# A hybrid decoder block on eight cores: the first output gate goes ahead of the last linear keys, with two more weight buffers

## The chip, the cores and the metric

One Trainium2 chip, eight NeuronCores, one program on all of them. The cores don't talk to each other. Each reads its own tokens and the whole stream of weights from HBM and writes 128 rows of the output. The time is the device time of one launch in microseconds, that of the slowest core; lower is better.

## The reference, cut to what matters

```python
h = rmsnorm(x, norm1_g)                       # x: (1, 1024, 1024), float32
aq, ak, av, gq, gk, gv, gr, glr, ga, gb = split(h @ w_in)
attn_out = dilated_attention_mixer(rope(aq), rope(ak), av)   # 3 groups x 4 heads
log_a = log_sigmoid(glr @ w_gate_lr + b_gate) / 16
o_gla = gla_chunked(gq, gk, gv, log_a)        # S_t = a_t S_{t-1} + k_t^T v_t ; o_t = q_t S_t
gla_out = rmsnorm(o_gla, gla_norm_g) * silu(gr)
mix = sigmoid(ga) * (attn_out @ w_branch_a) + sigmoid(gb) * (gla_out @ w_branch_b)
x = x + mix @ w_out
x = x + (silu(g) * u) @ w_ffn_down            # g, u = split(rmsnorm(x, norm2_g) @ w_ffn_in)
return rmsnorm(x, norm_f_g)
```

## The kernel before

**Units.** The weights come as a stream of 170 units of 128x1024 float32 (512 KB), in the order of `unit_plan`. For each unit SyncE (SP) issues one DMA into a slot (`raw`), ScalarE (ACT) rounds it to fp32r (`whi`, line 1007), VectorE (DVE) writes the remainder (`wlo`, line 1340), and TensorE (PE) makes three products of each tile (wlo with the high part of the activations, whi with the high part, whi with the low part), which together give nearly float32 accuracy. `token_unit` (lines 547 to 549) multiplies a unit by the core's own 128 tokens in six matmuls of 512 columns.

**Order.** Nothing is planned at run time: the four engines walk through hand-written programs, and each engine handles the units in the same order. `round_until(n)` on ACT and `split_until(n)` on DVE mean "treat every unit up to n, then go on". `ahead(name)` is `..._until(LAST[name] + 3)`. An engine that reaches such a call waits for the DMAs of those units before it does anything that stands behind it. The semaphore `multiplied` counts the units that PE has finished, `split` those that DVE has.

**Slots.** `slot_plan` gives each unit the slot that came free longest ago. Up to unit 59 there are six (`EARLY_SLOTS`), so the DMA of unit n waits until PE has finished unit n-6; from unit 60 (`LATE`, the first x unit) there are twelve, and from unit 79 fourteen. SP's queue is strictly in order.

**The stretch around the change**, in PE's order before: the linear keys of four heads, `gk0` to `gk3` (units 40 to 43, one unit for 48 matmuls of 512 columns, line 593); the output gate `gr0`, `gr1` (44 to 51); the branch gate `ga0`, `ga1` (52 to 59); then the eight pairs X and TV. `scores_times_x(c)` (X0 to X7, line 885, 24 matmuls) multiplies an x unit by the four heads' scores. ACT and DVE turn its result into `ah_hi` and `ah_lo` (lines 1248 and 1651), and `times_values(c)` (TV0 to TV7, line 898, 12 matmuls) multiplies these by the value weights. PE issues X0, X1, TV0, X2, TV1 and so on, and TV(c) waits for `ah_ready` c+1.

**The scores of a head.** `decayed(h)` is four small groups of matmuls (`decayed_part(h, 0)` to `(h, 3)`, lines 795 to 811) that stand between the matmuls of another unit; the last raises `at_done`. Then ACT rounds the scores (`round_scores`, lines 1184 and 1188) into `at_hi`, DVE masks them (`keep_causal`, line 1591) and writes `at_lo` (`split_scores`, lines 1597 and 1602). Before, head 2's stand in `gk3` and head 3's in `gr1`, one part behind each of its units.

**GpSimd (POOL)** multiplies the output gate by its gain (line 528) as soon as both halves of the gate are there.

The call that sets how far ACT and DVE go ahead of the X stage:

```python
LATE_AHEAD = 5
for c in range(KC):
    round_until(X_UNIT[c] + LATE_AHEAD)
    act.wait_ge(multiplied, X_UNIT[c] + 1)
    act.activation(ah_hi[c % 2][:, :, :], ...)
```

X_UNIT is 60, 61, 63, 67, 71, 75, 79, 81 and WV_UNIT 62, 64, 68, 72, 76, 80, 82, 83.

Of the kernel before, what the change touches and what calls it, by code (L numbers as in the profile page):

```python
# [30 lines left out]
P = 128  # L31
# [37 lines left out]
AHEAD = 3  # L69
LATE_AHEAD = 5  # L70
FFN_AHEAD = 4
# [7 lines left out]
def unit_plan():  # L79

    plan = []

    def add(name, parts):
        plan.extend((name, j) for j in range(parts))

    for name in ("k1", "gq", "v1", "q1", "k2", "q2", "v2", "q0", "k0", "v0"):
        add(name, 4)
    for h in range(HEADS):
        add(f"gk{h}", 1)
    for name in ("gr0", "gr1", "ga0", "ga1"):  # L90
        add(name, 4)
    plan.append(("x", 0))
    for c in range(KC):
        if c + 1 < KC:
            plan.append(("x", c + 1))
        plan.append(("wv", c))
        plan.extend(WITH_VALUES.get(c, ()))
    for name, parts in (("wa0", 2), ("wa1", 2), ("wb0", 4), ("wb1", 4)):
        add(name, parts)
    for name in ("wo", "in"):  # L100
        plan.extend((f"{name}{n}", j) for first in (0, 2) for n in range(2) for j in (first, first + 1))
    for f in range(2, FFN_STEPS + 2):
        if f < FFN_STEPS:
            add(f"in{f}", 4)
        add(f"down{f - 2}", 2)
    return plan
# [16 lines left out]
BORROWED_UNTIL = FIRST["v2"]  # L123
LOADED_BY = (*range(LAST_SLOTS), 6, 7, 8, 9)
LATEST = LAST["gb1"] + 1


def slot_plan():
# [40 lines left out]
def block_program(nc):  # L169
# [25 lines left out]
    with ExitStack() as ctx:  # L195
# [13 lines left out]

        slot_kb = [80 + 8 * s for s in range(EARLY_SLOTS)] + [160, 168, 176, 36, 44, 196, 64, 72, 16, 24, 48, 56]  # L210
        raw = [sb(f"raw{s}", kb, [P, UNIT]) for s, kb in enumerate(slot_kb)]
        wlo = [sb(f"wlo{s}", kb, [P, UNIT], F32R) for s, kb in enumerate(slot_kb)]
        whi = [sb(f"whi{s}", kb + 4, [P, UNIT], F32R) for s, kb in enumerate(slot_kb)]

# [5 lines left out]
        mask0 = sb("mask0", 153, [P, BAND])  # L220
        at_hi = sb("at_hi", 128, [P, KC, HEADS, P], F32R)
        at_lo = sb("at_lo", 144, [P, KC, HEADS, P], F32R)

# [223 lines left out]
        def _(pool):  # L447
# [48 lines left out]
            def level_keys(h):  # L496
# [10 lines left out]
                for blk in range(2):  # L507
# [26 lines left out]
        def _(pe):  # L534
# [279 lines left out]

            def decayed(h, first_k):

                return {first_k + part: lambda part=part: decayed_part(h, part) for part in range(4)}

# [39 lines left out]

            pe.wait_ge(gk_read, 2)
            gla_keys(3, decayed(2, 2))  # L860
            pe.wait_ge(z_read, HEADS)
            own("gr0", 0)
            for j in range(4):
                token_unit("gr1", j, bank(1), h3_hi[:, :, P:SUB], h3_lo[:, :, P:SUB])
                decayed_part(3, j)

            pe.wait_ge(gk_read, 3)
            own("ga0", 2)
            own("ga1", 3)


            def scores_times_x(c):
# [118 lines left out]
        def _(act):  # L991
# [188 lines left out]
            def round_scores(h):  # L1180

                act.wait_ge(at_done, h + 1)
                for t in range(4):
                    mm = act.activation(at_hi[:, t, h, :], ps[:, 6, t * P:(t + 1) * P], ACT.Copy, scale=rstd_sq[:, t:t + 1])
                mm.then_inc(at_rounded, 1)
                act.wait_ge(own_kept, h + 1)
                for t in range(4):
                    mm = act.activation(at_hi[:, 4 + t, h, :], at_own[:, t, :], ACT.Copy, scale=rstd_sq[:, 4 + t:5 + t])
                mm.then_inc(at_rounded, 1)
# [27 lines left out]
            soft_gate(3)  # L1217
            round_until(FIRST["gk1"] + GLA_AHEAD)
            round_scores(1)
            decays(3)  # L1220
            round_until(FIRST["gk2"] + GLA_AHEAD)
            round_scores(2)
            round_until(FIRST["gr0"] + 3)

            def output_gate(n):
                ahead(f"gr{n}")
                group_done(act, f"gr{n}")
# [94 lines left out]
        def _(dve):  # L1322
# [271 lines left out]
            def split_scores(h):  # L1594
                dve.wait_ge(at_rounded, 2 * h + 1)
                for t in range(4):
                    inst = dve.scalar_tensor_tensor(at_lo[:, t, h, :], ps[:, 6, t * P:(t + 1) * P], rstd_sq[:, t:t + 1],
                                                    at_hi[:, t, h, :].bitcast(F32), ALU.mult, ALU.subtract)
                inst.then_inc(at_ready, 1)
                dve.wait_ge(at_rounded, 2 * h + 2)  # L1600
                for t in range(4):
                    inst = dve.scalar_tensor_tensor(at_lo[:, 4 + t, h, :], at_own[:, t, :], rstd_sq[:, 4 + t:5 + t],
                                                    at_hi[:, 4 + t, h, :].bitcast(F32), ALU.mult, ALU.subtract)
                inst.then_inc(at_ready, 1)
# [40 lines left out]
            keep_causal(3)  # L1645
            split_scores(3)

            for c in range(KC):
                split_until(X_UNIT[c] + LATE_AHEAD)
                dve.wait_ge(ah_rounded, c + 1)  # L1650
# [220 lines left out]
```

## Time and profile before

| | |
|---|---|
| three timed executions | 463.9, 476.98, 478.48 us (median 476.98) |
| the profiled execution | 465.47 us; span of its slowest core (core 1) 463.4 us |
| spans of the eight cores | 451.7 to 463.4 us |
| busy on core 1 | PE 427.4 us (92%), DVE 329.0 (71%), ACT 294.1 (63%), POOL 39.4 (8%) |
| moved by DMA | 103.81 MB, mean 224 GB/s |
| longest chain on core 1 | PE 64%, DVE 21%, DMA 7%, ACT 4% of the span |

The span runs from the first to the last instruction of the profiled core; the execution's own time is 2.07 us longer. PE is busy nearly throughout, so what counts is where it is not, and where its granted clock is under full speed.

### The profile page before, as it was taken

The page shows a single profiled execution, that of the slowest core. Times are in us where ns is not written, and L with a number is a line of the kernel's source. Part 1 is how long each engine was busy: PE and PEld are TensorE (multiplying, and loading weights), DVE is VectorE, ACT ScalarE, POOL GpSimd, SP SyncE. Part 2 cuts the span into 40 slices and gives each one's busy share as a digit, 9 for nine tenths or more (in the row PEclk, how much of TensorE's full clock was granted, in tenths as well). Part 3 has the DMA queues.
Part 4 walks back from the last instruction along what each step waited for, and adds up shares of the span by engine and source line. Part 5 has one row for each costly group of instructions (what it writes and reads, how often), then busy time and mean ns, then how long its engine had stood idle before and what let it go on. Part 6 is the DMA issues. An engine that isn't in the chain of part 4 may idle for free.

```text
span 463.4 us, 5789 instructions; the slowest of 8 cores (451.7 to 463.4 us)
## 1 busy us (share of the span) xinstructions
PE 427.4 (92%) x2244; PEld 358.8 (77%) x2244; DVE 329.0 (71%) x435; ACT 294.1 (63%) x412; POOL 39.4 (8%) x44
## 2 busy tenths in 40 slices
PE   0979999799999999999996969999999999999994
PEld 0958998689977778888885858888867678888882
DVE  1669668971059596888459755565699999989974
ACT  3574677968920487384458554364867788687773
POOL 1100003503600000210012000000000000000000
PEclk9989999999999999999999988999999999999999
DMA  7999949956621120211098799869799899999961
GB/s 214 279 349 339 309 141 325 289 198 220 182 66 52 45 98 3 74 47 45 1 269 279 233 303 336 268 207 337 241 314 328 298 324 333 335 345 320 325 246 45
DMA packets 29371, 103.81 MB, mean 224 GB/s; under 512 B 3616, under 2 KB 3744, under 8 KB 29344
## 3 DMA queue, kind: packets, MB, share of 16 engines
q1 hardware_dynamic: 27504, 97.66, 64.3%
q10 hardware_dynamic: 1152, 4.19, 2.8%
q0 software_dynamic: 688, 1.58, 1.1%
q8 instruction: 18, 0.29, 0.3%
q14 instruction: 9, 0.07, 0.0%
HBM read 102.90 MB, written 0.52 MB: 223 GB/s over the span
## 4 chain that ended last, share of the span: by engine, by line
PE 64%; DVE 21%; DMA 7%; ACT 4%; SPq 2%; issue 1%; DVEq 0%; ACTq 0%
PE ps L593 17%; DVE wlo L1340 12%; DMA raw<-wstream 7%; PE ps L547 7%; PE ps L549 7%; PE ps L548 6%; PE ps L885 6%; PE ps L898 3%; PE ps L570 2%; PE ps L572 2%; PE ps L571 2%; PE ps L974 2%; PE ps L976 2%; PE ps L975 2%; ACT whi L1007 2%; PE ps L604 1%
## 5 line engine op out<-in xcount | busy, mean ns | idle before, releaser
L1340 DVE TENSOR_TENSOR wlo<-raw,whi 128x1024 fp32r<-128x1024 f32 x170 | 206.2, 1257 | 45.8 <-ACT whi L1007 45.3
L1007 ACT ACTIVATE whi<-raw 128x1024 fp32r<-128x1024 f32 x170 | 170.3, 1056 | 31.9 <-DMA raw<-wstream 29.8
L547 PE MATMUL ps<-wlo,h_hi 128*128 128x512 f32 x168 | 67.4, 401 | 10.3 <-DVE wlo L1340 10.3
L549 PE MATMUL ps<-whi,h_lo 128*128 128x512 f32 x168 | 66.1, 394 | 0.0
L548 PE MATMUL ps<-whi,h_hi 128*128 128x512 f32 x168 | 66.0, 393 | 0.0
L547 PEld LDWEIGHTS ps<-wlo,h_hi 128*128 128x128 f32 x168 | 31.8, 189 | 19.3 <-DVE wlo L1340 12.6
L549 PEld LDWEIGHTS ps<-whi,h_lo 128*128 128x128 f32 x168 | 31.8, 189 | 6.9
L593 PE MATMUL ps<-ht_lo,whi 128*128 128x512 f32 (+3 forms) x128 | 37.0, 370 | 0.0
L548 PEld LDWEIGHTS ps<-whi,h_hi 128*128 128x128 f32 x168 | 31.9, 190 | 5.9
L593 PE MATMUL ps<-ht_hi,whi 128*128 128x512 f32 (+3 forms) x128 | 35.3, 357 | 0.0
L593 PE MATMUL ps<-ht_hi,wlo 128*128 128x512 f32 (+3 forms) x128 | 35.2, 356 | 0.0
L467 POOL TENSOR_TENSOR ht_lo<-xt_raw,ht_hi 128x1024 fp32r<-128x1024 f32 x8 | 20.8, 2595 | 79.9 <-ACT ht_hi L1045 79.9
L593 PEld LDWEIGHTS ps<-ht_hi,whi 128*128 128x128 f32 x128 | 22.8, 188 | 3.4
L593 PEld LDWEIGHTS ps<-ht_hi,wlo 128*128 128x128 f32 x128 | 22.8, 188 | 3.4
L593 PEld LDWEIGHTS ps<-ht_lo,whi 128*128 128x128 f32 x128 | 21.5, 189 | 2.4 <-issue 0.2
L885 PE MATMUL ps<-at_hi,wlo 128*128 128x512 f32 (+1 forms) x64 | 23.2, 363 | 0.0
L885 PE MATMUL ps<-at_hi,whi 128*128 128x512 f32 (+1 forms) x64 | 23.2, 363 | 0.0
L885 PE MATMUL ps<-at_lo,whi 128*128 128x512 f32 (+1 forms) x64 | 23.0, 359 | 0.0
L1248 ACT ACTIVATE ah_hi<-ps,vecs 128x512 fp32r<-128x512 f32 x8 | 5.5, 687 | 24.1 <-PE ps L885 24.1
L1651 DVE SCALAR_TENSOR_TENSOR ah_lo<-ps,vecs,ah_hi 128x512 fp32r<-128x512 f32 x8 | 6.0, 750 | 19.0 <-ACT ah_hi L1248 19.0
L974 PE MATMUL ps<-wlo,hid_hi 128*128 128x512 f32 x44 | 18.1, 411 | 0.7 <-DVE hid_lo L1736 0.7
L976 PE MATMUL ps<-whi,hid_lo 128*128 128x512 f32 x44 | 17.2, 392 | 0.0
(255 smaller groups left out, 790.4 us busy)
## 6 DMA issues: line engine op xcount, KB each, us to landing
raw<-wstream SPq DMA_DIRECT2D x162, 512.0 KB, 7.1
xt_raw<-xt SPq DMA_DIRECT2D x8, 512.0 KB, 10.3
x_all<-xtok ACTq DMA_DIRECT2D x8, 512.0 KB, 4.4
raw<-xblk SPq DMA_DIRECT2D x8, 512.0 KB, 5.8
x_raw<-x3t SPq DMA_DIRECT2D x4, 256.0 KB, 8.4
x_sub<-xtok SPq DMA_DIRECT2D x2, 512.0 KB, 16.5
x<-xtok SPq DMA_DIRECT2D x1, 512.0 KB, 11.1
gain_sb<-gain SPq DMA_DIRECT2D x1, 512.0 KB, 12.9
```

What stands on the lines that cost most here:

```text
L467: pool.tensor_tensor(ht_lo[:, c, :], xt_raw[:, c, :], ht_hi[:, c, :].bitcast(F32), ALU.subtract)\
L547: pe.matmul(dst, x_hi[:, k, :], w_lo[:, kk, :], start=first, stop=False)
L548: pe.matmul(dst, x_hi[:, k, :], w_hi[:, kk, :], start=False, stop=False)
L549: mm = pe.matmul(dst, x_lo[:, k, :], w_hi[:, kk, :], start=False, stop=last)
L570: pe.matmul(bank(b), x_hi(k, t), w_lo[:, kk, :], start=(k == 0), stop=False)
L593: mm = pe.matmul(flat[:, at:at + m], a[:, kk, cols], x(k, at - h * width, m), start=at // HALF not in opened, stop=(k == KC - 1 and a is w ...
L885: mm = pe.matmul(dst[:, :, q:P], a[:, t, :], s[:, t, :, q:P], start=(t == 0 and s is at_lo), stop=(t == KC - 1 and a is x_lo), skip_group_ ...
L898: mm = pe.matmul(dst, a[c % 2][:, h, :], w[:, h, :], start=(c == 0 and h % 2 == 0 and w is w_lo), stop=(c == KC - 1 and a is ah_lo), skip_ ...
L974: pe.matmul(bank(4 + half), x_hi, w_lo[:, kk, :], start=first, stop=False)
L976: mm = pe.matmul(bank(4 + half), x_lo, w_hi[:, kk, :], start=False, stop=last)
L1007: act.activation(whi[SLOT[u]][:, :], raw[SLOT[u]][:, :], ACT.Copy).then_inc(rounded, 1)
L1340: dve.tensor_tensor(wlo[s][:, :], raw[s][:, :], whi[s][:, :].bitcast(F32), ALU.subtract)\
```

## The change

It does six things. (1) The four units of `gr0` stand ahead of `gk3` on every engine, and the parts of `decayed` are laid out anew: head 2's four behind the last two units of `gr0` and in the first two k-steps of `gk3`, head 3's behind the last two units of `gr1` and the first two of `ga0`. (2) Two more slots, 18 and 19, each made of two pieces of 4 KB that head 3's scores and some dead tiles hold at other times. They are in use for units 48 and 49 (`gr1` 0 and 1); SP waits for head 3's scans and logits before it loads them, and ACT waits for unit 49's product before it writes head 3's scores. From unit 50 to 55 the DMA thus waits for the unit eight places back in place of six. (3) The scores are stored by head (`[HEADS, KC, P]`, was `[KC, HEADS, P]`), so that head 3's lie in one piece; PE then reads the 512 columns of X's moving operand as four runs of 128 that lie 4 KB apart. (4) ACT's and DVE's orders follow: more units are rounded and split ahead of each head's scores, and ACT makes the second output gate before head 3's scores. (5) `LATE_AHEAD` is 2 for X0, 4 for X1 and 5 from then on. (6) POOL's product also waits until PE has finished TV2.

```diff
-LATE_AHEAD = 5
+LATE_AHEAD = (2, 4, 5, 5, 5, 5, 5, 5)
...
-    for h in range(HEADS):
-        add(f"gk{h}", 1)
-    for name in ("gr0", "gr1", "ga0", "ga1"):
-        add(name, 4)
+    for name, parts in (("gk0", 1), ("gk1", 1), ("gk2", 1), ("gr0", 4), ("gk3", 1), ("gr1", 4), ("ga0", 4), ("ga1", 4)):
+        add(name, parts)
...
-LOADED_BY = (*range(LAST_SLOTS), 6, 7, 8, 9)
+LOADED_BY = (*range(LAST_SLOTS), 6, 7, 8, 9, 10, 11)
+SCORE_SLOTS = (18, 19)
+SCORES_FROM, SCORES_UNTIL = FIRST["gr1"], FIRST["ga0"] + 2
...
+        if n == SCORES_FROM:
+            free.update({s: 0 for s in SCORE_SLOTS})
+        if n == SCORES_UNTIL:
+            for s in SCORE_SLOTS:
                 del free[s]
...
+        whi_kb = [kb + 4 for kb in raw_kb] + [156, 202]
+        raw_kb += [140, 172]
...
-        at_hi = sb("at_hi", 128, [P, KC, HEADS, P], F32R)
-        at_lo = sb("at_lo", 144, [P, KC, HEADS, P], F32R)
+        at_hi = sb("at_hi", 128, [P, HEADS, KC, P], F32R)
+        at_lo = sb("at_lo", 144, [P, HEADS, KC, P], F32R)
...
+                if SLOT[n] in SCORE_SLOTS:
+
+                    sp.wait_ge(b_cum_ready, 2 * HEADS)
+                    sp.wait_ge(z_done, HEADS)
...
             pool.wait_ge(gate_r_ready, 2)
+            pool.wait_ge(multiplied, WV_UNIT[2] + 1)
             pool.tensor_tensor(silu_r[:, :, :], silu_r[:, :, :],
...
+            def gate_and_scores(name, b, parts):
+
+                for j in range(4):
+                    token_unit(name, j, bank(b), h3_hi[:, :, P:SUB], h3_lo[:, :, P:SUB])
+                    if j in parts:
+                        decayed_part(*parts[j])
...
-            gla_keys(3, decayed(2, 2))
             pe.wait_ge(z_read, HEADS)
-            own("gr0", 0)
-            for j in range(4):
-                token_unit("gr1", j, bank(1), h3_hi[:, :, P:SUB], h3_lo[:, :, P:SUB])
-                decayed_part(3, j)
+            gate_and_scores("gr0", 0, {2: (2, 0), 3: (2, 1)})
+            gla_keys(3, decayed(2, 0, (2, 3)))
+            gate_and_scores("gr1", 1, {2: (3, 0), 3: (3, 1)})
 
             pe.wait_ge(gk_read, 3)
-            own("ga0", 2)
+            gate_and_scores("ga0", 2, {0: (3, 2), 1: (3, 3)})
             own("ga1", 3)
...
-                        mm = pe.matmul(dst[:, :, q:P], a[:, t, :], s[:, t, :, q:P],
+                        mm = pe.matmul(dst[:, :, q:P], a[:, t, :], s[:, :, t, q:P],
...
                 act.wait_ge(at_done, h + 1)
+                if h == 3:
+                    act.wait_ge(multiplied, LAST_IN_SCORES + 1)
...
-            round_until(FIRST["gk1"] + GLA_AHEAD)
+            round_until(FIRST["gk3"])
             round_scores(1)
             decays(3)
-            round_until(FIRST["gk2"] + GLA_AHEAD)
+            round_until(FIRST["ga0"])
             round_scores(2)
-            round_until(FIRST["gr0"] + 3)
+            round_until(FIRST["ga0"] + 2)
...
             output_gate(0)
-            round_until(FIRST["ga0"] + 1)
+            round_until(FIRST["ga0"] + 3)
+            output_gate(1)
+            round_until(FIRST["ga1"])
             round_scores(3)
-            output_gate(1)
...
-                round_until(X_UNIT[c] + LATE_AHEAD)
+                round_until(X_UNIT[c] + LATE_AHEAD[c])
...
             log_decays(3)
-            split_until(FIRST["gk1"] + GLA_AHEAD)
+            split_until(FIRST["gr0"] + 2)
             differences(3)
             keep_causal(1)
             split_scores(1)
             decay_keys(2)
+            split_until(FIRST["gk3"])
             decay_queries(3)
-            split_until(FIRST["gk2"] + GLA_AHEAD)
+            split_until(FIRST["gr1"] + 3)
             keep_causal(2)
             split_scores(2)
+            split_until(FIRST["ga0"] + 1)
             decay_keys(3)
-            split_until(FIRST["ga0"] + 1)
+            split_until(FIRST["ga1"])
             keep_causal(3)
             split_scores(3)
```

## Rows read from the trace of the kernel before

**Rows 1.** The cores: span and mean granted clock of four of the eight.

```profile
core 1: 463.4 us, clock 0.987
core 2: 459.6 us, clock 0.987
...
core 4: 460.5 us, clock 0.989
core 5: 451.7 us, clock 0.999
```

**Rows 2.** TensorE's timeline on core 1: its three long pauses (in brackets).

```profile
250.71 0.50 PE L547 MATMUL ps<-wlo,h_hi 128*128 128x512 f32 x1 [1.89 <-DVE wlo L1340]
...
254.05 0.50 PE L547 MATMUL ps<-wlo,h_hi 128*128 128x512 f32 x1 [1.68 <-DVE wlo L1340]
...
274.95 0.55 PE L898 MATMUL ps<-wlo,ah_hi 128*128 128x256 f32 x1 [4.55 <-DVE ah_lo L1651]
```

**Rows 3.** Core 1 by stretches: busy time, granted clock, DMA share and rate.

```profile
220.00:230.00 10.00, 10.00 (x58) 8.62 (x59) 3.65 (x10) 3.21 (x10) 0.73 (x2) 1.00 0.01 2
...
270.00:280.00 10.00, 5.45 (x23) 4.86 (x22) 6.04 (x6) 5.16 (x6) 0.00 (x0) 0.68 0.99 324
...
400.00:440.00 40.00, 40.00 (x183) 32.94 (x182) 36.86 (x38) 30.54 (x39) 0.00 (x0) 1.00 1.01 331
```

**Rows 4.** The chain that ended last, core 1, around the pauses: start, length, what.

```profile
250.85 3.15 DVE wlo L1340
...
261.20 10.61 DMA raw<-wstream
271.83 1.06 ACT whi L1007
```

**Rows 5.** Timelines of DVE, POOL and ACT on core 1, around the last head's scores.

```profile
246.04 0.74 DVE L1591 COPY_PREDICATED at_own<-gla_mask,ps 128x512 f32<-128x512 int32 x1 [0.42 <-PE ps L811]
...
249.44 1.22 DVE L1340 TENSOR_TENSOR wlo<-raw,whi 128x1024 fp32r<-128x1024 f32 x1
...
250.02 2.90 POOL L528 TENSOR_TENSOR silu_r<-silu_r,gla_gain 128x1024 f32<-128x1024 f32 x1 [14.68 <-ACT silu_r L1228]
...
253.90 1.28 ACT L1239 ACT_TABLE_LOAD   x1
255.75 0.69 ACT L1239 ACTIVATE sig_a<-ps,stats 128x512 f32<-128x512 f32 x1 [0.56 <-PE ps L549]
```

**Rows 6.** TensorE on core 1: first matmul of gr0, X0 and TV1; one of X1.

```profile
230.93 0.39 PE L547 MATMUL ps<-wlo,h_hi 128*128 128x512 f32 x1
...
261.00 0.39 PE L885 MATMUL ps<-at_lo,whi 128*128 128x512 f32 x1
...
269.25 0.34 PE L885 MATMUL ps<-at_hi,whi 128*128 128x384 f32 x1
...
283.56 0.33 PE L898 MATMUL ps<-wlo,ah_hi 128*128 128x256 f32 x1
```

**Rows 7.** TensorE on core 4: first matmul of gr0, X0, TV0 and TV1.

```profile
234.00 0.39 PE L547 MATMUL ps<-wlo,h_hi 128*128 128x512 f32 x1
...
264.05 0.39 PE L885 MATMUL ps<-at_lo,whi 128*128 128x512 f32 x1
...
274.62 0.36 PE L898 MATMUL ps<-wlo,ah_hi 128*128 128x256 f32 x1 [1.17 <-DVE ah_lo L1651]
...
280.72 0.33 PE L898 MATMUL ps<-wlo,ah_hi 128*128 128x256 f32 x1
```

**Rows 8.** TensorE on core 5: first matmul of X0 and TV1.

```profile
256.51 0.39 PE L885 MATMUL ps<-at_lo,whi 128*128 128x512 f32 x1
...
271.83 0.33 PE L898 MATMUL ps<-wlo,ah_hi 128*128 128x256 f32 x1
```

**Rows 9.** TensorE on core 2: first matmul of gr0, first of X0.

```profile
231.22 0.39 PE L547 MATMUL ps<-wlo,h_hi 128*128 128x512 f32 x1
...
263.83 0.39 PE L885 MATMUL ps<-at_lo,whi 128*128 128x512 f32 x1
```

More of the change, by code:

```diff
@@ L135, in slot_plan @@
             for s in BORROWED:
+                del free[s]
+        if n == SCORES_FROM:
+            free.update({s: 0 for s in SCORE_SLOTS})
+        if n == SCORES_UNTIL:
+            for s in SCORE_SLOTS:
                 del free[s]
@@ L151 @@
 LAST_BORROWER = max(n for n in range(UNITS) if SLOT[n] in BORROWED)
+LAST_IN_SCORES = max(n for n in range(UNITS) if SLOT[n] in SCORE_SLOTS)
 XT_AFTER = [FIRST["k2"] + 2 * k for k in range(KC)]
@@ L208, in block_program @@
         h3_lo = sb("h3_lo", 72, [P, KC, SUB], F32R)
[L210 to L213, printed above, removed]
+        raw_kb = [80 + 8 * s for s in range(EARLY_SLOTS)] + [160, 168, 176, 36, 44, 196, 64, 72, 16, 24, 48, 56]
+        whi_kb = [kb + 4 for kb in raw_kb] + [156, 202]
+        raw_kb += [140, 172]
+        raw = [sb(f"raw{s}", kb, [P, UNIT]) for s, kb in enumerate(raw_kb)]
+        wlo = [sb(f"wlo{s}", kb, [P, UNIT], F32R) for s, kb in enumerate(raw_kb)]
+        whi = [sb(f"whi{s}", kb, [P, UNIT], F32R) for s, kb in enumerate(whi_kb)]
         xt_raw = sb("xt_raw", 128, [P, KC, S])
@@ L813, in decayed_part, with decayed @@
                     mm.then_inc(at_done, 1)
-            def decayed(h, first_k):
-                return {first_k + part: lambda part=part: decayed_part(h, part) for part in range(4)}
+            def decayed(h, first_k, parts=range(4)):
+                return {first_k + n: lambda part=part: decayed_part(h, part) for n, part in enumerate(parts)}
+            def gate_and_scores(name, b, parts):
[3 more added lines that the diff above has]
+                        decayed_part(*parts[j])
             def near_output():
@@ L1182, in round_scores @@
                 act.wait_ge(at_done, h + 1)
+                if h == 3:
+                    act.wait_ge(multiplied, LAST_IN_SCORES + 1)
                 for t in range(4):
-                    mm = act.activation(at_hi[:, t, h, :], ps[:, 6, t * P:(t + 1) * P], ACT.Copy, scale=rstd_sq[:, t:t + 1])
+                    mm = act.activation(at_hi[:, h, t, :], ps[:, 6, t * P:(t + 1) * P], ACT.Copy, scale=rstd_sq[:, t:t + 1])
                 mm.then_inc(at_rounded, 1)
@@ L1187, in round_scores @@
                 for t in range(4):
-                    mm = act.activation(at_hi[:, 4 + t, h, :], at_own[:, t, :], ACT.Copy, scale=rstd_sq[:, 4 + t:5 + t])
+                    mm = act.activation(at_hi[:, h, 4 + t, :], at_own[:, t, :], ACT.Copy, scale=rstd_sq[:, 4 + t:5 + t])
                 mm.then_inc(at_rounded, 1)
@@ L1217, in _ @@
             soft_gate(3)
-            round_until(FIRST["gk1"] + GLA_AHEAD)
+            round_until(FIRST["gk3"])
             round_scores(1)
             decays(3)
-            round_until(FIRST["gk2"] + GLA_AHEAD)
+            round_until(FIRST["ga0"])
             round_scores(2)
-            round_until(FIRST["gr0"] + 3)
+            round_until(FIRST["ga0"] + 2)
             def output_gate(n):
-                ahead(f"gr{n}")
                 group_done(act, f"gr{n}")
@@ L1596, in split_scores @@
                 for t in range(4):
-                    inst = dve.scalar_tensor_tensor(at_lo[:, t, h, :], ps[:, 6, t * P:(t + 1) * P], rstd_sq[:, t:t + 1],
-                                                    at_hi[:, t, h, :].bitcast(F32), ALU.mult, ALU.subtract)
+                    inst = dve.scalar_tensor_tensor(at_lo[:, h, t, :], ps[:, 6, t * P:(t + 1) * P], rstd_sq[:, t:t + 1],
+                                                    at_hi[:, h, t, :].bitcast(F32), ALU.mult, ALU.subtract)
                 inst.then_inc(at_ready, 1)
@@ L1601, in split_scores @@
                 for t in range(4):
-                    inst = dve.scalar_tensor_tensor(at_lo[:, 4 + t, h, :], at_own[:, t, :], rstd_sq[:, 4 + t:5 + t],
-                                                    at_hi[:, 4 + t, h, :].bitcast(F32), ALU.mult, ALU.subtract)
+                    inst = dve.scalar_tensor_tensor(at_lo[:, h, 4 + t, :], at_own[:, t, :], rstd_sq[:, 4 + t:5 + t],
+                                                    at_hi[:, h, 4 + t, :].bitcast(F32), ALU.mult, ALU.subtract)
                 inst.then_inc(at_ready, 1)
@@ L1648, in _ @@
             for c in range(KC):
-                split_until(X_UNIT[c] + LATE_AHEAD)
+                split_until(X_UNIT[c] + LATE_AHEAD[c])
                 dve.wait_ge(ah_rounded, c + 1)
```

## The prediction

> **What bounds the kernel now.** I read the spans of the cores first, then TensorE's pauses, then what released each. The cores end between 451.7 and 463.4 us [rows 1]. On the slowest, core 1, PE is busy 427.4 of 463.4 us, so only its pauses and its clock can give time. In the stretch that the change touches there are three pauses: 1.89 us ahead of `ga0`'s third unit, 1.68 ahead of its fourth and 4.55 ahead of TV0, 8.12 us in all [rows 2]. The other pauses of this core lie at the start, before any unit of this stretch, or in the tail, or are short, and nothing in the diff reaches them.
>
> The stretches tell why the units come late [rows 3]. From 220 to 230 us the DMA moves 2 GB/s, since PE works on a single unit of linear keys (48 matmuls and four parts of scores) and no slot comes free. The output and branch gates behind it eat a unit in 1.36 us (six matmuls of 0.227, worked out in part 2), and the DMA runs full at 270 and at 400. The chain says what ended the pauses [rows 4]: a split of 3.15 us on DVE for the second, and a DMA that took 10.61 us from the free slot to landing, then its rounding, for the third. After the third pause the granted clock is down: 0.68 in the mean of 270 to 280 us, with 324 GB/s beside it [rows 3].
>
> **A tail of constant length.** The first matmul of TV1 to the end takes 463.4-283.56 = 179.84 us on core 1, 460.5-280.72 = 179.78 on core 4 and 451.7-271.83 = 179.87 on core 5 [rows 1, 6 to 8]. The cores come to TV1 up to 11.7 us apart and need the same time for the rest. So each microsecond won before TV1 on a core is won at its end. From `gr0` to X0 is 30.07 us on core 1 and 30.05 on core 4 [rows 6, 7]; the first two pauses, 3.57, are in it on each of the eight cores, within 0.3. From X0 to TV1 core 5, which has no pause there, takes 15.32 us [rows 8]; core 4 takes 16.67 (a pause of 1.17) and core 1 22.56 [rows 6, 7]. Core 1's excess of 7.24 is 4.55 of pause and 2.7 of matmuls at 1.2 in place of 2.4 GHz. Core 2 takes 32.61 from `gr0` to X0, 2.55 more than core 1 [rows 9], again a lowered clock (0.987 over its span, core 5's 0.999 [rows 1]); two more cores do so. I take the 30.07 and 15.32 as what a core needs, and ask what the change leaves of the pauses.
>
> **Part 1, order and slots.** Before, between the end of `gk2` and that of `gk3`, one new unit could be fetched until `gk3` was done. Now unit 50 is fetched at the end of `gk2`, and 51 to 54 as `gr0`'s four units are finished, 48 and 49 earlier still: five more units by the time at which `gk3` and `gr0` are both done. At 1.6 us a unit (0.524 MB at 331 GB/s [rows 3]) that is 8 us of DMA, put into the empty stretch. The matmuls are the same ones, so the end of `gk3` plus `gr0` stays, at 230.93+4x1.36 = 236.4 us on core 1 [rows 6]. The new order has a small price ahead of it: DVE reads head 2's keys, and only then splits `gr0`'s last unit, 1.22 us [rows 5]; PE's part (2,0) covers 0.9 of it. I charge 0.3. SP's new wait stands ahead of every later load, but it is for scans and logits of the softened gates, which the decays of head 3 need anyway. If it held units 48 and 49 to 220 us and they took the longest landing, 10.6 [rows 4], they would be there at 230.6, before PE wants them at 236.4: nothing. ACT's wait for unit 49 is over long before head 3's scores: nothing. ACT and DVE round and split four more units between heads 1 and 3; DVE was busy 3.65 us in the 10 us from 220 on, ACT 3.21 [rows 3], and that takes them: nothing.
>
> **Part 2, around head 3's scores.** Before, `at_done` came at 246.04 on core 1, and DVE masked, wrote `at_lo` and then split unit 54, until 250.66: 4.62 us [rows 5], against two units of PE. The pause of 1.89 [rows 2] says that these take 4.62-1.89 = 2.73, so 1.365 a unit and 0.227 a matmul. Now the part comes behind `ga0`'s second unit (at some 248.9 on core 1: two units later than before and the 0.3), DVE has split up to 56 by then, and three units, 4.09 us, lie between it and unit 57. The same 4.62 us leaves a pause of 0.5. The next danger is unit 59: behind the scores (ACT is through with them before DVE, which takes 3.4 us; I take 2.2) ACT rounds 57 and 58 (1.06 each [rows 4]), loads a table (1.28), makes the sigmoid (0.6 to 0.69 [rows 5]), rounds 59 and DVE splits it: 2.2+2.1+1.3+0.6+1.1+1.2 = 8.5 us behind `at_done`. PE gets there after five units and the pause, 6.8+0.5 = 7.3 us. I charge 1.0 of the 1.2 between them, as ACT's operations overlap a little. Bounds for both: 0, and the 3.57 of today.
>
> **Part 3, POOL's product.** The second pause is the split at 250.85, 3.15 us for an operation that takes 1.22; POOL's product runs from 250.02 to 252.92 [rows 4, 5]. With the product behind TV2, no split of the gates meets it. There it may hold a DVE operation by up to 1.93 us; a later X of 4.6 us covers it, and its reader stands behind TV7. Zero; if the long split had another cause, 1.9 us stay. The Trainium skill, SBUF — State Buffer, section "SBUF: two separate sides", says that a VectorE operation with two SBUF inputs and a GpSimd one that reads SBUF exclude each other, the later waiting for the whole of the earlier. By that rule the split would end at 252.92+1.22 = 254.14, and the trace has 254.00: it agrees, and the 1.9 is gone.
>
> **Part 4, `LATE_AHEAD`.** TV0 waited for `ah_lo`, which stood on DVE and ACT behind units 63 to 65, the last of them fetched when `ga1` was finished (261.2) and landed at 271.83 [rows 4]. With a lead of 2, ACT goes on after unit 62, which it has had to round before `ga1`'s sigmoid in any case. Then `ah_hi` needs only X0, and DVE has until the end of X1. The 4.55 on core 1 and 1.17 on core 4 [rows 2, 7] go, the low clock behind them too. What is late next is `ah_hi` of X1, behind unit 65; it has X2, 4.6 us, more. Zero, at most the 4.55 moved.
>
> **Part 5, scores by head.** 192 matmuls read runs of 128 columns 4 KB apart. The nearest row is X's form with 384 columns, which already reads four separate runs of 96, 512 B apart: 0.34 us where 512 columns in one run take 0.39 [rows 6], 128 columns at 2.4 GHz less and nothing for the gaps. ACT and DVE write the same 128 columns per operation. I take zero, between 0 and a price given below.
>
> **The sum.** A core saves 3.57-(0.3+0.5+1.0) = 1.8 us before X0, and its excess over 15.32 after it. Core 1: 463.4-1.8-7.24 = 454.4. Core 2: 459.6-1.8-2.55-0.4 = 454.9. Core 4: 460.5-1.8-1.35 = 457.4, the slowest then, as its `gr0` begins 3.07 us behind core 1's for reasons of the first 100 us. The execution's own time is 465.47 for a span of 463.4, so 457.4+2.1 = **459.5 us**, 6 us (1.3%) less. Of the three timed executions 463.9 lies beside the profiled one and two lie 11.5 to 13 above. The sum is made on the profiled one's scale; with the median shown as its base the same saving gives 471.
>
> **Rivals.**
> - *The start decides (about the bound of 2%).* If no core begins `gr0` as late as core 4, cores 1 and 2 end last: 454.9+2.1 = 457.0, or 455.2 if the pauses before X0 go wholly. For it: seven cores begin `gr0` at 231.2 or before. Against: one late core is enough, and where a launch's last core has a short third pause, little is saved.
> - *Full DMA takes it back.* From 400 to 440 us the DMA share is 1.01 at 331 GB/s [rows 3]. If the stream sets the end, PE meets later the units that it outran, and the tail grows by what was saved: 465.5. Against: the equal tails above, and the five units that go into the empty stretch. The Trainium skill, SBUF — State Buffer, section "A bandwidth-pool intuition that's wrong", calls HBM almost always the bottleneck end to end, and gives some 358 GB/s per core. By that figure the rate here is near the top and this rival stands; the equal tails speak against it.
> - *The clock falls again.* If the 0.5 and 1.0 lower core 4's clock as the pauses did core 2's, 2.55 us come on top: 462.
> - *The strided read costs (slower).* If each run of 128 columns were paid as a matmul of its own, some 0.11 us a run, a matmul of 0.227 would cost 0.44. The 120 full ones alone would add 25 us: 485. It decides from 0.05 us each (6/120) on. The 384-column row speaks against it.
> - *The order moves the pause only*: another engine's turn before `ga1` costs the 3.57 again, and core 4 gains 1.35 us, core 1 7.24: 461.3.
>
> **Chances and range.** Forecast (457.5 to 461) 0.52; start (455 to 457.5) 0.22; DMA 0.10; clock 0.08; moved pause 0.05; stride 0.03. A measurement of this kernel tells 2% from no change, that is below 456.2 or above 474.8 on the profiled scale: 0.27 faster (half of the start, and a part of the forecast, should the last core usually have the long third pause of core 1 here), 0.68 within, 0.05 slower (the stride, and DMA at its worst). The range is 454 (the start, with no pause left) to 472 (the forecast on the scale of the median, 471; the DMA rival ends at 465.5).
>
> **What the new profile would show.** No 4.55 ahead of TV0 and 15.3 us from X0 to TV1 on all cores; pauses of 0.5 and 1.0 in `ga1`; no split over 1.3 us in the gates; several units' worth of traffic between 210 and 230; X's matmuls at 0.39 us; TV1 to the end 179.8 us. A longer tail proves the DMA rival, a longer matmul in X the stride.

## The result and the profile after

The changed kernel takes 458.72 us in the median of four executions (457.56 to 459.34); the forecast was 459.5. The ratio to the kernel before is 0.987, 95% interval 0.9845 to 0.9895: 1.3% faster, clear of no change but inside the 2% that the forecast took as its bound for a telling one. (This ratio leaves out two executions of the kernel before, 476.98 and 478.48 us, in which the chip was disturbed, as the ratios and medians further down leave out all such executions; the other two took 463.9 and 464.35, and 458.72 over their median is 0.988.) The profiled execution took 457.56 us, and its slowest core is now core 5. The spans:

```profile
core 1: 453.3 us, clock 0.989
core 2: 451.9 us, clock 0.992
...
core 4: 450.9 us, clock 0.997
core 5: 455.5 us, clock 0.991
```

They answer to [rows 1]: 450.9 to 455.5 us over the eight cores, where they were 451.7 to 463.4. The spread went down from 11.7 to 4.6 us; how much of that is the change and how much the launch is worked out below. TensorE's timeline on core 5 (line 560 is `token_unit`, 824 the last group of a head's scores, here head 1's, 903 X, 916 TV) shows the pauses in brackets:

```profile
213.74 0.64 PE L824 MATMUL ps<-q_l,k_l 128*128 128x64 f32 x4
...
217.03 0.39 PE L560 MATMUL ps<-wlo,h_hi 128*128 128x512 f32 x1
...
255.05 0.50 PE L560 MATMUL ps<-wlo,h_hi 128*128 128x512 f32 x1 [0.52 <-DVE wlo L1360]
...
258.84 0.50 PE L560 MATMUL ps<-wlo,h_hi 128*128 128x512 f32 x1 [0.78 <-DVE wlo L1360]
...
260.33 0.39 PE L903 MATMUL ps<-at_lo,whi 128*128 128x512 f32 x1
...
268.57 0.34 PE L903 MATMUL ps<-at_hi,whi 128*128 128x384 f32 x1
...
275.65 0.33 PE L916 MATMUL ps<-wlo,ah_hi 128*128 128x256 f32 x1
```

The pauses of 1.89, 1.68 and 4.55 us [rows 2] are two of 0.52 and 0.78. `gr0` now begins before `gk3`, so its first matmul no longer marks the same work. The group of head 1's scores stands in `gk2` in both kernels and serves as the mark from here on. On core 5 of the kernel before it is this:

```profile
207.92 0.64 PE L811 MATMUL ps<-q_l,k_l 128*128 128x64 f32 x4
```

From it to X0, **the gates' stretch**, core 5 took 256.51-207.92 = 48.59 us and now takes 260.33-213.74 = 46.59. From X0 to TV1 it is 15.32 before and after, and TV1 to the end 455.5-275.65 = 179.85. Read so on all cores:

| us | mark to X0 | X0 to TV1 | TV1 to the end |
|---|---|---|---|
| before, eight cores | 48.59 to 51.18, mean 49.51 | 15.31 to 22.56, mean 16.61 | 179.78 to 180.29 |
| after, eight cores | 46.59 to 46.63, mean 46.60 | 15.31 to 15.34, mean 15.33 | 179.78 to 180.02 |

After the change all eight cores do the same to within 0.04 us in each of the two stretches; what is left of their spread is when they come to the mark. That moves from launch to launch: the latest core comes to it at 213.74 us here and at 217.14 in e1_lead5 below, which has the same code up to there. The cores came to the mark 207.92 to 215.44 us into their spans before (7.5 us apart), and 209.14 to 213.74 after (4.6 apart). So of the 7.1 us by which the spread of the ends shrank, 2.9 were there at the mark. In the mean a core saves 2.9 us before X0 and 1.3 between X0 and TV1. Core 5 by stretches, answering to [rows 3]:

```profile
210.00:220.00 10.00, 10.00 (x53) 8.41 (x52) 7.06 (x21) 4.92 (x12) 0.00 (x0) 1.00 0.39 127
220.00:230.00 10.00, 10.00 (x57) 8.23 (x56) 9.53 (x15) 6.74 (x10) 3.29 (x3) 1.00 0.66 242
230.00:240.00 10.00, 10.00 (x45) 8.26 (x44) 7.02 (x14) 6.11 (x12) 0.50 (x1) 1.00 0.04 5
...
250.00:260.00 10.00, 8.70 (x39) 6.59 (x38) 7.65 (x13) 9.11 (x15) 0.00 (x0) 1.00 0.73 228
...
270.00:280.00 10.00, 10.00 (x60) 8.90 (x59) 5.37 (x7) 5.05 (x6) 0.00 (x0) 1.00 1.01 328
```

The stretch from 220 to 230 us moves 242 GB/s in place of 2, PE is busy for all of 270 to 280 us, and the clock is full in each. The empty stretch has not gone: it has moved behind `gr0`, where PE now works on `gk3` (230 to 240 us, 5 GB/s). Between the issue of unit 48 and that of 49 lay 15.3 us in the kernel before; now 14.1 us lie between 54 and 55. What differs is how far ahead the stream stands when the gates begin: at the first matmul of `gr1`, with `gk3` and `gr0` both done, 50 units had landed on each core before, and 55 have landed now. The chain on core 5 ahead of unit 59, which answers to [rows 4]:

```profile
250.38 1.14 ACT at_hi L1204 x4
251.53 1.16 ACT at_hi L1208 x4
252.69 1.90 ACT whi L1025 x2
254.60 1.28 ACT L1259
255.89 0.69 ACT sig_a L1259
256.58 0.96 ACT whi L1025
257.56 1.24 DVE wlo L1360
```

It is the sequence that the forecast priced at 8.5 us (scores, two units, table, sigmoid, unit 59, split); it takes 257.56+1.24-250.38 = 8.42. The wait for the transfer of unit 65 is in no core's chain any more. POOL's product now runs on core 5 at 286.27 us, for 2.41 us.

### The profile page after: what moved, and what is told of

The parts are those of the page before. It is cut to its first block, busy times and chain, and to the rows that moved or that the text cites. A ratio compares the mean times of both kernels' runs of the same rounds, so it can differ in the third digit from the quotient of the medians.

```text
span 455.5 us, 5789 instructions; the slowest of 8 cores (450.9 to 455.5 us)
## 1 busy us (share of the span) xinstructions
PE 426.3 (94%) x2244; PEld 357.6 (79%) x2244; DVE 328.9 (72%) x435; ACT 293.1 (64%) x412; POOL 42.4 (9%) x44
## 4 chain that ended last, share of the span: by engine, by line
PE 66%; DVE 20%; DMA 5%; ACT 4%; SPq 2%; issue 1%; DVEq 0%; ACTq 0%
PE ps L606 18%; DVE wlo L1360 11%; PE ps L903 8%; PE ps L560 7%; PE ps L561 6%; PE ps L562 6%; DMA x_sub<-xtok 4%; PE ps L916 2%; PE ps L583 2%; PE ps L585 2%; PE ps L584 2%; PE ps L992 2%; PE ps L994 2%; PE ps L993 2%; ACT whi L1025 1%; PE ps L617 1%
## 5 line engine op out<-in xcount | busy, mean ns | idle before, releaser
L561 PE MATMUL ps<-whi,h_hi 128*128 128x512 f32 x168 | 66.1, 394 | 0.0
L993 PE MATMUL ps<-whi,hid_hi 128*128 128x512 f32 x44 | 17.2, 391 | 0.0
```

The costliest lines, as they stand in the source:

```text
L561: pe.matmul(dst, x_hi[:, k, :], w_hi[:, kk, :], start=False, stop=False)
L993: pe.matmul(bank(4 + half), x_hi, w_hi[:, kk, :], start=False, stop=False)
```

## The experiments

Twelve more kernels were timed, each beside the kernel before, to which the ratios are. They ran in three groups, in which the median of the kernel before was 466.2 us (e1 to e4), 465.4 (e5 to e8) and 465.4 (e9 to e12); a plain ratio of the medians differs from the ratio shown by up to 0.3%. The last two columns come from one profiled execution of each kernel, eight cores.

| kernel | median, us | ratio, 95% interval | mark to X0, mean (range) | X0 to TV1, mean (range) |
|---|---|---|---|---|
| after | 458.7 | 0.987 (0.9845, 0.9895) | 46.60 (46.59 to 46.63) | 15.32 (15.31 to 15.34) |
| e1_lead5 | 460.9 | 0.9903 (0.9863, 0.9943) | 46.61 (46.59 to 46.62) | 15.59 (15.32 to 16.79) |
| e3_product_early | 459.7 | 0.9882 (0.9847, 0.9917) | 46.63 (46.58 to 46.87) | 15.33 (15.31 to 15.42) |
| e12_order_and_slots | 460.8 | 0.9893 (0.9873, 0.9914) | 46.61 (46.59 to 46.64) | 15.66 (15.31 to 16.02) |
| e11_lead_and_product | 461.2 | 0.9909 (0.9877, 0.9942) | 47.73 (47.02 to 48.26) | 15.35 (15.31 to 15.44) |
| e2_lead_only | 462.6 | 0.9932 (0.9912, 0.9953) | 50.10 (48.59 to 51.14) | 15.32 (15.31 to 15.32) |
| e6_product_only | 463.9 | 0.9969 (0.9923, 1.0015) | 47.76 (47.02 to 48.94) | 16.14 (15.40 to 17.79) |
| e4_by_head_only | 465.4 | 1.0009 (0.9977, 1.0042) | 49.71 (48.58 to 51.14) | 16.76 (15.31 to 19.37) |
| e5_six_slots | 466.6 | 1.0026 (0.999, 1.0061) | 53.16 (50.26 to 56.38) | 15.33 (15.32 to 15.34) |
| e7_order_only | 466.3 | 1.0025 (0.9984, 1.0065) | 52.32 (50.27 to 54.54) | 15.68 (15.31 to 16.31) |
| e8_one_more_unit | 459.1 | 0.9864 (0.984, 0.9888) | 46.20 (45.67 to 46.74) | 15.36 (15.32 to 15.44) |
| e9_sigmoid_later | 459.7 | 0.9876 (0.9855, 0.9896) | 46.33 (45.62 to 47.04) | 15.42 (15.40 to 15.44) |
| e10_both_ahead | 461.2 | 0.9906 (0.9886, 0.9926) | 46.89 (45.73 to 47.91) | 15.82 (15.40 to 17.03) |

**The lead, undone and alone.**

```diff
 # after
-LATE_AHEAD = (2, 4, 5, 5, 5, 5, 5, 5)
+LATE_AHEAD = (5, 5, 5, 5, 5, 5, 5, 5)
```

> The changed kernel with LATE_AHEAD 5 for every c, as before (part 4 undone). Theory: two causes fed the pause of up to 4.55 us ahead of TV0, the place of ah_hi behind unit 65 and the late landing of that unit. The earlier stream alone makes the landing early, so ah_hi is late by little: a pause of 0 to 1 us ahead of TV0 on each core, gk2's end to X0 unchanged at 43.3 us, time 458.7 to 460. Rival (the lead alone made the gain ahead of TV0): pauses of 1 to 4.5 us ahead of TV0 on the cores, time 461 to 464.

Six cores have no pause ahead of TV0 to speak of, and two have 0.41 and 1.25 us. On core 4 TensorE's row is the first below; the second fence is its chain.

```profile
270.88 0.36 PE L916 MATMUL ps<-wlo,ah_hi 128*128 128x256 f32 x1 [1.25 <-DVE ah_lo L1673]
```

```profile
260.39 7.34 DMA raw<-wstream
...
267.75 1.07 ACT whi L1025
...
268.84 1.23 DVE wlo L1360
270.07 0.67 DVE ah_lo L1673
```

The chain is the old one [rows 4], with 7.34 us for the transfer in place of 10.61. In the mean of the eight cores unit 65 lands 6.7 us after its issue in the kernel before and 5.8 here; over the profiled executions it is 6.7 to 6.9 in the five kernels with the old order and 5.8 to 6.4 in this one, the changed one, e3 and e12. So the theory holds in the main: the earlier stream shortens the landing, and the lead takes the transfer out of the path. Its numbers were short: the one pause of 1.25 is over the 1 us expected, and the median of 460.9 over the 460. The slowest core, 7, has no pause there; it came to the mark only at 217.14 us. In time this kernel and the changed one can't be told apart (the intervals overlap).

```diff
 # before
-LATE_AHEAD = 5
+LATE_AHEAD = (2, 4, 5, 5, 5, 5, 5, 5)
```

> The kernel before with LATE_AHEAD (2, 4, 5, 5, 5, 5, 5, 5) alone. Theory: the pauses of 1.88 and 1.68 us in ga0 stay, the one ahead of TV0 goes on all cores, and X0 to TV1 is 15.3 us everywhere; time 460.5 to 463 (1 to 3 us under the kernel before), the less as the last core need not be one with that pause. Rival (the late unit holds whatever stands behind it): the pause comes back ahead of TV1, X0 to TV1 stays at 15.3 to 22.6 us, time 464 to 465.

X0 to TV1 is 15.3 us on all eight cores and the pauses in `ga0` stay. TensorE on core 7, the slowest (461.7 to 463.41 us in ten executions):

```profile
253.13 0.50 PE L547 MATMUL ps<-wlo,h_hi 128*128 128x512 f32 x1 [1.88 <-DVE wlo L1340]
...
256.46 0.80 PE L547 MATMUL ps<-wlo,h_hi 128*128 128x512 f32 x1 [1.51 <-DVE wlo L1340]
...
265.65 0.39 PE L885 MATMUL ps<-at_lo,whi 128*128 128x512 f32 x1
...
274.89 0.33 PE L898 MATMUL ps<-wlo,ah_hi 128*128 128x256 f32 x1
```

```profile
250.00:260.00 10.00, 6.61 (x20) 4.56 (x19) 9.58 (x12) 7.93 (x11) 2.89 (x1) 0.72 0.55 195
```

The matmul behind the second pause takes 0.80 us in place of 0.50: the clock is at its lower level there (0.72 granted in the mean of 250 to 260 us, the row in the second fence), and this core needs 50.85 us from the mark to X0 where those at full clock need 48.6. One tuple alone gives about half of the change's gain (0.7% of 1.3%).

**POOL's wait, undone and alone.**

```diff
 # after
             pool.wait_ge(gate_r_ready, 2)
-            pool.wait_ge(multiplied, WV_UNIT[2] + 1)
```

> The changed kernel without POOL's wait for TV2 (part 3 undone). Theory: the product then runs at some 245 to 248 us and meets the split of unit 56, which grows from 1.23 to some 2.9 us; but PE wants that unit only some 5 us later, so pauses stay 0.52 and 0.77 and the time 458.7. Rival (the wait is worth the 1.9 us that I gave it, whatever the order): a further pause of 1.2 to 1.9 us in ga0 or ga1, time 460 to 461.

DVE and POOL on core 1:

```profile
248.66 1.42 DVE L1359 TENSOR_TENSOR wlo<-raw,whi 128x1024 fp32r<-128x1024 f32 x1 [3.48 <-ACT whi L1024]
```

```profile
246.62 2.39 POOL L540 TENSOR_TENSOR silu_r<-silu_r,gla_gain 128x1024 f32<-128x1024 f32 x1 [3.56 <-ACT silu_r L1246]
```

The product meets the split only for its last 0.35 us and lengthens it by 0.2 (the expectation had 1.7); PE wants that unit four microseconds later. The pauses stay as they were, and seven cores take 46.6 us to X0 as before; core 1 takes 46.87, the cause of its 0.27 open. The time is that of the changed kernel within the intervals. The same line in the old order:

```diff
 # before
             pool.wait_ge(gate_r_ready, 2)
+            pool.wait_ge(multiplied, WV_UNIT[2] + 1)
```

> The kernel before with POOL's wait for TV2 alone (part 3). Theory: the split of 3.15 us becomes 1.22, the second pause of 1.68 us shrinks to 0.1 or less on all cores, the first of 1.88 stays, the low clock behind the two pauses goes on most cores; time 461.5 to 463.5. Rival (the long split had another cause): both pauses stay, time 464 to 465.

TensorE on core 0, the slowest of its profiled execution:

```profile
253.81 0.50 PE L548 MATMUL ps<-wlo,h_hi 128*128 128x512 f32 x1 [1.88 <-DVE wlo L1341]
...
275.37 0.36 PE L899 MATMUL ps<-wlo,ah_hi 128*128 128x256 f32 x1 [2.29 <-DVE ah_lo L1652]
```

The second pause is gone on all eight cores, which shows its cause: 49.51 us from mark to X0 becomes 47.76 in the mean. A part of that is lost to the next wait: unit 65 still takes 6.8 us to land in the mean, and five cores pause 0.2 to 2.3 us ahead of TV0. From the mark to TV1 the mean goes from 66.1 to 63.9 us, and the longest, core 0's, is 66.0. In time no gain is shown: the median, 463.9, lies just above the 461.5 to 463.5 expected, and the interval of 0.9969 holds 1.

**Both together, without the new order.**

```diff
 # before
-LATE_AHEAD = 5
+LATE_AHEAD = (2, 4, 5, 5, 5, 5, 5, 5)
...
+            pool.wait_ge(multiplied, WV_UNIT[2] + 1)
```

> The kernel before with LATE_AHEAD (2, 4, 5, ...) and POOL's wait, nothing else: parts 3 and 4 without the new order and slots. Theory: each pause has its own cause and the sum is additive: the pause of 1.88 us in ga0 stays, the others go, gk2's scores to X0 take 47.0 us against 46.6 in the changed kernel and 48.6 before, X0 to TV1 15.3; time 459.5 to 461, so that the order and the slots are worth some 0.5 to 1.5 us beside these two lines. Rival (the earlier stream is the base of the gain): without it the transfers land late and further pauses appear ahead of X0 and TV0, time 462 to 465.

```profile
250.22 0.50 PE L548 MATMUL ps<-wlo,h_hi 128*128 128x512 f32 x1 [1.88 <-DVE wlo L1341]
...
258.39 0.50 PE L548 MATMUL ps<-wlo,h_hi 128*128 128x512 f32 x1 [1.03 <-DVE wlo L1341]
```

This is TensorE on core 4. The 1.88 stays everywhere; on four cores a pause of 0.3 to 1.0 us appears ahead of `ga1`'s last unit or of X0. On two more, 2 and 5, no further pause comes but the clock falls behind the 1.88, and they take 48.2 us to X0. Core 2:

```profile
250.00:260.00 10.00, 8.12 (x35) 6.36 (x34) 8.27 (x14) 8.00 (x15) 0.00 (x0) 0.89 0.76 234
```

So the mean is 47.73 and not 47.0, and the ratio 0.9909. Two lines of the change give some 0.9% of its 1.3%.

**Order and slots.**

```diff
 # after
-LATE_AHEAD = (2, 4, 5, 5, 5, 5, 5, 5)
+LATE_AHEAD = (5, 5, 5, 5, 5, 5, 5, 5)
...
-            pool.wait_ge(multiplied, WV_UNIT[2] + 1)
```

> The changed kernel with LATE_AHEAD 5 and without POOL's wait: order, slots and scores by head alone. Theory: pauses of 0.52 and 0.77 us in ga1, up to 1.3 us ahead of TV0 on some cores, POOL's product covers a split that PE wants later; time 459.5 to 461.5. Rival: the product or the lead costs more without the other, 462 or more.

The rest of the change gives 0.9893 on its own, with pauses of 0.2 to 0.52 us ahead of TV0 on five cores. Each half has most of the gain, since both take away the second pause and all or most of the third: 1.1% and 0.9% make 1.3%.

Order and slots were then parted, by taking the two slots away:

```diff
 # after
-        if n == SCORES_FROM:
-            free.update({s: 0 for s in SCORE_SLOTS})
-        if n == SCORES_UNTIL:
-            for s in SCORE_SLOTS:
-                del free[s]
...
-                if h == 3:
-                    act.wait_ge(multiplied, LAST_IN_SCORES + 1)
```

> The changed kernel without the two more slots: six up to unit 59, all orders as changed (part of part 2 undone). Theory: the orders need the slots. Unit 53 is then fetched only when gk3 is done, DVE must split it ahead of head 3's keys, and PE waits for those in gr1: a pause of some 4 to 5 us ahead of head 3's first part, time 462 to 465, with a lowered clock on top on some cores. Rival (the empty stretch is used by the order alone): pauses as in the changed kernel, time 458 to 460.

TensorE, ACT and DVE on core 0:

```profile
246.46 2.04 PE L802 MATMUL ps<-q_l,k_end 128*128 128x128 f32 x8 [5.42 <-issue]
```

```profile
242.32 1.06 ACT L1019 ACTIVATE whi<-raw 128x1024 fp32r<-128x1024 f32 x1 [11.28 <-DMA raw<-wstream]
```

```profile
243.40 1.23 DVE L1352 TENSOR_TENSOR wlo<-raw,whi 128x1024 fp32r<-128x1024 f32 x1 [10.06 <-ACT whi L1019]
244.55 1.22 DVE L1576 TENSOR_TENSOR k_end<-ps,k_end 128x1024 f32<-128x1024 f32 x1
```

ACT stands 11.28 us for unit 53, DVE reads head 3's keys only behind its split, and PE waits for them, 3.4 to 5.4 us on every core. (The row names no releaser; DVE's last read of these keys ends at 246.36, 0.1 us ahead of PE's matmul.) Behind the pause the clock is down on seven of the eight (here the eight small matmuls take 2.04 us, 1.05 to 1.13 in the changed kernel). All that the lead and the product give is lost: the ratio is 1.0026, and the median of 466.6 lies above the 465 that was the worst expected. With these undone too:

```diff
 # e5_six_slots
-LATE_AHEAD = (2, 4, 5, 5, 5, 5, 5, 5)
+LATE_AHEAD = (5, 5, 5, 5, 5, 5, 5, 5)
...
-            pool.wait_ge(multiplied, WV_UNIT[2] + 1)
```

> The changed kernel without the slots, with LATE_AHEAD 5 and without POOL's wait: the order of gr0 and gk3 with its turns on ACT and DVE, and the scores by head, alone. Theory: the pause of 4 to 5 us in gr1 as without the slots, and a pause of 1 to 4.5 us ahead of TV0: 464 to 469, no better than the kernel before. Rival (the order is the gain): 458 to 461.

The ratio is 1.0025, with the same pause in `gr1`, 3.3 to 5.2 us. The pause of 1 to 4.5 us that was expected ahead of TV0 did not come: it is 0.79 at most. On this slot plan the lead and the product change nothing that can be measured in the time.

**Scores by head alone.**

```diff
 # before
-        at_hi = sb("at_hi", 128, [P, KC, HEADS, P], F32R)
-        at_lo = sb("at_lo", 144, [P, KC, HEADS, P], F32R)
+        at_hi = sb("at_hi", 128, [P, HEADS, KC, P], F32R)
+        at_lo = sb("at_lo", 144, [P, HEADS, KC, P], F32R)
...
-                        mm = pe.matmul(dst[:, :, q:P], a[:, t, :], s[:, t, :, q:P],
+                        mm = pe.matmul(dst[:, :, q:P], a[:, t, :], s[:, :, t, q:P],
```

> The kernel before with the scores stored by head alone (part 5). Theory: no cost, X's matmuls at 0.39 us each, 0.227 from start to start, X0 to X1 4.6 us, time as before within 0.3%. Rival (runs 4 KB apart cost PE something): 0.01 to 0.2 us more for each of 192 matmuls, 2 to 25 us more in time.

TensorE on core 6:

```profile
258.45 0.39 PE L885 MATMUL ps<-at_lo,whi 128*128 128x512 f32 x1
...
266.69 0.34 PE L885 MATMUL ps<-at_hi,whi 128*128 128x384 f32 x1
```

No cost is seen: X's matmuls take 0.39 us at 512 columns and 0.34 at 384, in this kernel as in the kernel before [rows 6] and the changed one, core 6 takes the same 15.3 us from X0 to TV1, and the ratio is 1.0009.

**What is left: the pauses of 0.52 and 0.77 us.**

```diff
 # after
-            round_until(FIRST["ga1"])
+            round_until(FIRST["ga1"] + 1)
...
-            split_until(FIRST["ga1"])
+            split_until(FIRST["ga1"] + 1)
```

> The changed kernel with one more unit (57, ga1's second) rounded and split ahead of head 3's scores. Theory: the pause of 0.52 us ahead of that unit goes, and ACT reaches the sigmoid and unit 59 1.0 us earlier while PE comes 0.5 earlier, so that the pause of 0.77 shrinks to 0.2 to 0.4: some 1.0 us less, 457.7. Rival (unit 57 lands too late, and the scores wait behind it): the scores come late, a pause of 0.5 us or more ahead of X0, no gain.

The 0.52 goes (0.26 is left on one core); the other does not shrink as expected but is 0.65 to 1.2 us, and on core 7 the rival's pause ahead of X0 comes too, 0.52 us. DVE on core 0:

```profile
246.36 1.23 DVE L1360 TENSOR_TENSOR wlo<-raw,whi 128x1024 fp32r<-128x1024 f32 x1 [1.84 <-ACT whi L1025]
247.50 0.73 DVE L1611 COPY_PREDICATED at_own<-gla_mask,ps 128x512 f32<-128x512 int32 x1
```

Unit 57 is there only as the scores are due (246.4). Its split puts the mask back by 1.1 us, and ACT's second half of the scores with it. The stretch to X0 is 0.4 us shorter in the mean; in time no saving can be measured.

```diff
 # after
             def branch_gate(name, n, b, dst, signal):
-                ahead(f"{name}{n}")
+                ahead(f"{name}{n}", 5 if (name, n) == ("ga", 0) else AHEAD)
```

> The changed kernel with one edit: ACT rounds units 59 and 60 ahead of ga0's sigmoid and its table. Theory: the pause of 0.77 us ahead of unit 59 is ACT's order, so it goes, the 0.52 stays, none comes ahead of X0; gk2's scores to X0 take 45.8 in place of 46.6 us, time some 0.8 less, 458. Rival (unit 60 lands late and holds the sigmoid, or DVE is the bound): a pause of 0.5 us or more ahead of X0.

The rival holds in the main. TensorE and ACT on core 5:

```profile
261.44 0.47 PE L903 MATMUL ps<-at_lo,whi 128*128 128x512 f32 x1 [1.33 <-ACT sig_a L1259]
```

```profile
258.23 1.06 ACT L1025 ACTIVATE whi<-raw 128x1024 fp32r<-128x1024 f32 x1 [2.01 <-DMA raw<-xblk]
259.31 1.28 ACT L1259 ACT_TABLE_LOAD   x1
260.61 0.69 ACT L1259 ACTIVATE sig_a<-ps,stats 128x512 f32<-128x512 f32 x1
```

ACT now stands 2.01 us for unit 60, an x unit, with the sigmoid behind it that X0 needs. The pause ahead of unit 59 goes and one of 0.2 to 1.3 us comes ahead of X0 on seven cores, 0.5 or more on five of them. The mean to X0 is 46.33 us, 0.27 less than in the changed kernel and 0.5 more than expected.

```diff
 # e8_one_more_unit
-                ahead(f"{name}{n}")
+                ahead(f"{name}{n}", 5 if (name, n) == ("ga", 0) else AHEAD)
```

> The same edit on top of the kernel with unit 57 split ahead of head 3's scores. Theory: both pauses in ga1 go or shrink to 0.3 us in all; gk2's scores to X0 take 45.3 to 45.8 us where unit 57 lands before the scores are due, and up to 46.6 on cores where its split pushes the mask back; time 457.5 to 459. Rival: DVE's work between head 3's scores and X0 (3.4 us of scores, three splits) is the bound, and the pause moves to X0 in full: 46.3 us or more on all cores.

Both the theory and the rival were wrong. PE has no pause in the gates and comes to X0 earlier, but unit 60 lands no earlier (42.5 to 44.7 us behind the mark, 42.3 to 43.7 in the changed kernel). The pause ahead of X0 is 0.85 to 3.05 us, and X0 starts up to 47.91 us behind the mark. The bound is the transfer and not DVE, as ACT on core 1 shows:

```profile
258.18 1.06 ACT L1025 ACTIVATE whi<-raw 128x1024 fp32r<-128x1024 f32 x1 [3.17 <-DMA raw<-xblk]
```

None of the three is measurably faster than the changed kernel.

## Why the prediction was right, and where it was off

- **The three pauses and their causes.** Right. The lead alone takes the one ahead of TV0 from all cores. POOL's wait alone takes the second. The new place of head 3's scores leaves 0.52 of the first (0.5 forecast), with eight slots and with six.
- **The tail of constant length.** Right here, and what carried the sum: 179.8 to 180.0 us on 15 of the 16 cores of the two profiled executions and 180.3 on the last, though they come to TV1 from 271.1 to 283.6 us. The rival in which full DMA takes the gain back fell with it: from 270 to 280 us the DMA is full (1.01 at 328 GB/s) and PE busy for all ten. The Trainium skill, SBUF — State Buffer, section "A bandwidth-pool intuition that's wrong", calls HBM almost always the bottleneck end to end. The trace disagrees for this kernel's tail. But the length is a usual value and not a fixed one: on 27 of the 96 cores of the twelve experiments the tail is over 180.1 us, and the longest is 182.71, on core 5 of e11_lead_and_product. PE has there a pause that other cores don't have, for a unit that came late:

```profile
290.63 0.50 PE L886 MATMUL ps<-at_lo,whi 128*128 128x512 f32 x1 [1.58 <-DVE wlo L1341]
```

  Over all the profiled cores the length shows no relation to the arrival at TV1 (correlation 0.03), so it is noise on the sum and not the rival's lost gain.
- **Sizes.** The saving up to X0 was put at 1.8 us on each core and is 48.59-46.59 = 2.0. The 0.3 charged ahead of `gr0`'s last unit did come, though no bracket shows it. On core 5 that unit's first matmul starts 1.13 us behind the first of the eight small ones; what follows the same eight in the kernel before starts 0.89 behind. DVE ends the first of the two splits below at 222.35.

```profile
221.28 1.13 PE L808 MATMUL ps<-q_l,k_end 128*128 128x128 f32 x8
222.41 0.50 PE L560 MATMUL ps<-wlo,h_hi 128*128 128x512 f32 x1
```

```profile
221.09 2.60 DVE L1360 TENSOR_TENSOR wlo<-raw,whi 128x1024 fp32r<-128x1024 f32 x2
```

  From the mark to the first matmul of `gr1` it is 24.3 us on all eight cores, and was 24.0. The term that was off is the 1.0 ahead of unit 59, which is 0.77: the chain took its 8.4 of 8.5 us, but PE needed 7.7 us for its five units and the pause, and not 7.3. So 1.88+1.66, less 0.24, 0.52 and 0.78, gives the 2.0. The excess over 15.32 us went wholly, 7.24 on core 1 and 1.35 on core 4, and the 2.55 of lowered clock on core 2 with it: all cores now have 46.6.
- **The sum, and luck in it.** It was read for the core that comes latest to the mark, 215.44 us in that execution; 215.44+46.6+15.32+179.85 = 457.2 of span, 459.3 with the 2.07 around it. In the profiled execution of the changed kernel the latest comes at 213.74, hence 457.56. The four timed executions, 457.56 to 459.34, span these two. The rival by which the start decides was about this term, and its size, 2 us, is that of the difference. Nothing in the forecast fixed it: over the fourteen profiled executions the latest arrival lies between 213.74 and 218.32 us. That the median came within 0.8 us of 459.5 is in part luck; what is shown is the saving from the mark on.
- **Part 3 was credited with too much.** The forecast gave the end of the second pause to POOL's wait. In the new order it ends without it: the product meets a split that has 4 us to spare. The wait is worth its pause in the old order only. The Trainium skill, SBUF — State Buffer, section "SBUF: two separate sides", says that whichever of the two operations starts first has the shared port pair for its whole length, and the other is blocked. The trace agrees in both orders: the split ends 1.1 us behind POOL's end, at 250.08 behind 249.01 in e3_product_early and at 254.00 behind 252.92 in the kernel before.
- **Part 1 had the slots as a gain by themselves, and they are first a condition.** Its five more units by the end of `gk3` and `gr0` are right as units landed, 55 for 50; of units fetched it is two more, 55 for 53, and by X0 both kernels have issued 65. The forecast let ACT and DVE take the units ahead of the scores for nothing. That is so only with the two slots; with six, the same orders cost 3.4 to 5.4 us on every core.
- **The stride, the lowered clock and the moved pause**, the other rivals, did not come in the changed kernel. The moved pause came in e5_six_slots and in e10_both_ahead.

## What to carry to other kernels

Measure from a mark to a mark on every core before forecasting: where a later stretch takes about the same time however late a core comes, a pause saved ahead of it is saved in the end. The time of the slowest core holds one more term, when that core comes to the mark, and a change may not touch it. A "treat all units up to n" call in front of a result is a wait for unit n's transfer, and here the cheapest cure was to ask for fewer units in front of it. Where several edits cure one chain, undo and apply each alone: one line gave half of the gain here, another nothing in its final place, and the orders cost more than they give without their buffers.

## What the runs showed of the hardware beyond this

- The same two pauses, 1.88 and 1.4 to 1.7 us, leave the clock full on some cores and lower it on others of one execution. In the kernel before, core 0 keeps 1.00 from 250 to 260 us and takes 48.59 us from mark to X0; core 2, with 1.88 and 1.42, has the row below and takes 51.18:

```profile
250.00:260.00 10.00, 7.19 (x20) 5.25 (x21) 8.53 (x7) 8.04 (x9) 2.90 (x1) 0.66 0.62 195
```

  The clock costs 2.3 to 2.6 us on three of eight cores. In e11_lead_and_product the 1.88 alone lowered it on two of eight (cores 2 and 5). The pauses of 0.52 and 0.77 did this on none of the eight.
- A split that begins as POOL's product still runs takes 1.42 us where 0.35 of the product is left and 3.15 where 2.07 is: it ends 1.1 us behind the product in both.
